# Layer 1's channel norm in blocks of two tiles, and level scores for the columns of right halves only

**Profiler page.** How to read it: one execution, slowest core, us unless ns; L and a number is a source line. 1 busy time by engine, 2 the same in 40 slices (tenths; PEclk the granted TensorE clock), 3 DMA queues, 4 the chain that set the end, 5 groups by cost and what they waited for, 6 DMA issues and landing times.

```text
span 2751.0 us, 54739 instructions
## 1 busy us (share of the span) xinstructions
PE 2619.3 (95%) x22336; PEld 2451.8 (89%) x22336; DVE 1578.9 (57%) x2323; ACT 982.1 (36%) x1079; POOL 314.5 (11%) x283
## 2 busy tenths in 40 slices
PE   6699989999999999999999999988999999999998
PEld 3289878989999999999999998887999999999998
DVE  2356444455445545545556889985665564554554
ACT  1133324332322323323344454444433333333333
POOL 1102042100000000000021334531100000000000
PEclk9599999999999999999999999999999999999999
DMA  9977877979999999999755445453565565555553
GB/s 326 346 233 232 275 242 240 302 245 304 296 296 297 297 295 296 299 304 295 252 176 165 141 159 172 133 171 123 153 183 175 177 183 176 177 181 180 175 180 108
DMA packets 589981, 616.17 MB, mean 224 GB/s; under 512 B 10431, under 2 KB 584093, under 8 KB 589313
## 3 DMA queue, kind: packets, MB, share of 16 engines
q1 hardware_dynamic: 583154, 591.70, 68.8%
q0 software_dynamic: 6720, 22.96, 2.7%
HBM read 602.77 MB, written 13.26 MB: 224 GB/s over the span
## 4 chain that ended last, share of the span: by engine, by line
PE 84%; DVE 8%; DMA 5%; ACT 2%; issue 1%; POOL 0%; SPq 0%; DVEq 0%; ACTq 0%; POOLq 0%
PE ps L788 25%; PE ps L789 24%; PE ps L790 24%; PE pm L846 5%; DMA araw_first<-in_w_ada 3%; DMA out_new_gla_sample<-st 1%; PE pm L861 1%; DVE z L2172 1%; PE pm L954 1%; DVE w_lo L1712 1%; DVE acc L2172 1%; PE ps L846 1%; DVE st L2016 0%; ACT w_hi L1296 0%; DMA raw<-in_ev_w_in 0%
## 5 line engine op out<-in xcount | busy, mean ns | idle before, releaser
L1712 DVE TENSOR_TENSOR w_lo<-raw,w_hi 128x1024 fp32r<-128x1024 f32 x705 | 879.4, 1249 | 957.7 <-ACT w_hi L1296 956.4
L1296 ACT ACTIVATE w_hi<-raw 128x1024 fp32r<-128x1024 f32 x736 | 778.3, 1059 | 1545.2 <-PE ps L790 1485.4
L788 PE MATMUL ps<-h_hi,w_hi 128*128 128x264 f32 x3840 | 1123.9, 293 | 26.5 <-DVE w_lo L1712 12.4
L789 PE MATMUL ps<-h_lo,w_hi 128*128 128x264 f32 x3840 | 1102.4, 287 | 0.0
L790 PE MATMUL ps<-h_hi,w_lo 128*128 128x264 f32 x3840 | 1101.3, 287 | 0.0
L788 PEld LDWEIGHTS ps<-h_hi,w_hi 128*128 128x128 f32 x3840 | 733.8, 191 | 60.7 <-issue 42.7
L789 PEld LDWEIGHTS ps<-h_lo,w_hi 128*128 128x128 f32 x3840 | 732.7, 191 | 0.6
L790 PEld LDWEIGHTS ps<-h_hi,w_lo 128*128 128x128 f32 x3840 | 732.5, 191 | 0.0
L788 PE MATMUL ps<-f_hi,w_hi 128*128 128x264 f32 x2048 | 587.5, 287 | 0.0
L789 PE MATMUL ps<-f_lo,w_hi 128*128 128x264 f32 x2048 | 583.7, 285 | 0.0
L790 PE MATMUL ps<-f_hi,w_lo 128*128 128x264 f32 x2048 | 583.0, 285 | 0.0
(11 more groups left out here) (305 smaller groups left out, 1463.5 us busy)
## 6 DMA issues: line engine op xcount, KB each, us to landing
araw<-in_w_ada SPq DMA_DIRECT2D x160, 1024.0 KB, 9.2
raw<-in_mlp_w_up SPq DMA_DIRECT2D x128, 1024.0 KB, 5.8
raw<-in_mlp_w_down SPq DMA_DIRECT2D x128, 1024.0 KB, 5.6
raw<-in_od_w_in SPq DMA_DIRECT2D x48, 1024.0 KB, 5.2
araw_first<-in_w_ada SPq DMA_DIRECT2D x32, 1024.0 KB, 10.0
raw<-in_ev_w_in SPq DMA_DIRECT2D x32, 1024.0 KB, 5.9
raw<-in_ev_w_out SPq DMA_DIRECT2D x16, 1024.0 KB, 5.8
raw<-in_od_w_out SPq DMA_DIRECT2D x16, 1024.0 KB, 5.6
```

Of the source, the lines that this page charges most:

```text
L788: nc.tensor.matmul(acc, w_hi[:, slot, cols], xh[:, k, :], start=(k == 0), stop=False)
L789: nc.tensor.matmul(acc, w_hi[:, slot, cols], xl[:, k, :], start=False, stop=False)
L1296: nc.scalar.activation(w_hi[:, u, :], raw[:, p, u, :], ACT.Copy).then_inc(hi_ready, 1)
L1712: nc.vector.tensor_tensor(w_lo[:, p, u, :], raw[:, p, u, :], w_hi[:, u, :].bitcast(F32), ALU.subtract).then_inc(lo_ready, 1)
```

**Timings so far.**

| what | value |
|---|---|
| median of 3 runs | 2753.38 us (2752.88 to 2753.43) |
| profiled execution | 2752.86 us, span 2751.0 us |
| TensorE matmul busy | 2619.3 us (95%), 22336 instructions |
| VectorE busy | 1578.9 us (57%) |
| ScalarE busy | 982.1 us (36%) |
| chain that ended last, by engine | PE 84%, DVE 8%, DMA 5%, ACT 2% |
| granted TensorE clock, 1860 to 1870 us | 1.00 |
| granted TensorE clock, 1880 to 1884 us | 0.50 |

**Computes.**

```python
def gated_linear_recurrence(q, k, v, log_a, s0):      # layer 0: 4 heads; layer 1: 8 heads; key width 128
    ...
    scores = jnp.einsum('bhtd,bhtsd,bhsd->bhts', qc, decay, kc)   # decayed, causal
    ...

def layer_norm(x, g, b):
    mu = jnp.mean(x, axis=-1, keepdims=True)
    var = jnp.mean(jnp.square(x - mu), axis=-1, keepdims=True)
    return (x - mu) * lax.rsqrt(var + EPS) * g + b

def odd_mixer(h, ...):                                 # layer 1
    z = h @ w_in                                       # 2048 -> 6144
    ...
    cv = lax.conv_general_dilated(...)                 # depthwise, 31 taps, 1024 channels
    cv = jax.nn.silu(layer_norm(cv + conv_b, ln_g, ln_b))
    y = jnp.concatenate([o, cv], axis=-1) @ w_out      # 2048 -> 2048
    return y, ...
```

**Modification.** Two parts. From level 1 on, the score matmuls take as moving operand, and write, only the columns of right halves: of each run of 2w positions (w = 1, 2, ... 64) the second w, so 64 columns out of 128. The predicated copy goes over the same columns with the mask cut in the same way. Second, the norm of layer 1: the scaling, SiLU, rounding and low part are done in four blocks of two tiles where there were two of four; TensorE waits within a unit for each block; the sums of squares come after three of the v = 0 units and not four; and the split of the weights of the v = 1 halves, which stood behind the norm on ScalarE and VectorE, is put between its steps.

```diff
@@ -401,6 +401,11 @@
             v = t.rearrange("p h (n s w) -> p h n s w", s=2, w=w)
             return v[:, :, :, 0, :], v[:, :, :, 1, :]
 
+        def right_half(t, lv):
+
+
+            return t.rearrange("p (n s w) -> p n s w", s=2, w=1 << lv)[:, :, 1, :]
+
         def kv_bank(q, h):
 
             dv = HEADS[q]["dv"]
@@ -950,9 +955,13 @@
                         pe.wait_ge(sc_taken, SETS * q + i)
                         lhs = rhs = [[fac[:, (i - 1) % 2, h, c * CH:(c + 1) * CH] for h in range(HG)] for c in range(NCH)]
                     for c in range(NCH):
+                        dst = pm[:, c, :].rearrange("p (h t) -> p h t", h=HG)
                         for h in range(HG):
-                            last = nc.tensor.matmul(pm[:, c, h * CH:(h + 1) * CH], lhs[c][h], rhs[c][h],
-                                                    start=True, stop=True)
+                            if i == 0:
+                                last = nc.tensor.matmul(dst[:, h, :], lhs[c][h], rhs[c][h], start=True, stop=True)
+                            else:
+                                last = nc.tensor.matmul(right_half(dst[:, h, :], i - 1), lhs[c][h], right_half(rhs[c][h], i - 1),
+                                                        start=True, stop=True)
                     last.then_inc(sc_psum, 1)
                     yield
                     if i in hd["turns"]:
@@ -1123,7 +1132,14 @@
 
             def mix_wait(n):
 
-                return lambda u, kk: None if kk else pe.wait_ge(mix_ready, 4 * n + u + 1)
+
+                def ready(u, kk):
+                    if n == 0 or u < 2:
+                        if kk == 0:
+                            pe.wait_ge(mix_ready, 4 * n + u + 1)
+                    elif kk % 2 == 0:
+                        pe.wait_ge(mix_ready, 2 * u + 3 + kk // 2)
+                return ready
 
             pe.wait_ge(pool_taken, 4)
             gemm(8, G0["out0"], h_hi, h_lo, mix_wait(0), norm=1, a0=ADA_OUT0)
@@ -1253,7 +1269,7 @@
                         pe.wait_ge(conv_step, 1 + 8 * (TAPS + 1))
                         pe.wait_ge(cv_done, 4)
                         ln_sums(3, (6, 7), 40).then_inc(ln_psum, 1)
-                    if v == 0 and u == 3:
+                    if v == 0 and u == 2:
                         pe.wait_ge(ors_ready, 8)
                         for j in range(2):
                             pe.wait_ge(ln_sq, j + 1)
@@ -1668,20 +1684,23 @@
             for i in range(2):
                 act.wait_ge(ln_cent, i + 1)
                 nc.scalar.activation(z[:, 32 + 4 * i:36 + 4 * i, :], z[:, 40 + 4 * i:44 + 4 * i, :], ACT.Square).then_inc(ln_sq, 1)
+            g4 = G0["out1"]
+            hi(g4 + 1, 0, 1)
+            hi(g4 + 1, 1, 1)
             act.wait_ge(ln_psum, 2)
             step(nc.scalar.activation(lnv[:, :], pm[:, 0, 0:T], ACT.Ln, bias=eps_t[:, :], scale=1.0 / 1024))
             nc.scalar.activation(rstd[:, :], lnv[:, :], ACT.Exp, scale=-0.5).then_inc(ln_rstd, 1)
-            for i in range(2):
+            for i in range(4):
                 act.wait_ge(ln_done, i + 1)
-                for j in range(4 * i, 4 * i + 4):
+                for j in range(2 * i, 2 * i + 2):
                     g_, b_ = VB["od_ln_g"] + j, VB["od_ln_b"] + j
                     last = nc.scalar.activation(z[:, 40 + j, :], z[:, 40 + j, :], ACT.Silu, bias=vb[:, b_:b_ + 1], scale=vb[:, g_:g_ + 1])
                 last.then_inc(cv_ready, 1)
                 act.wait_ge(cv_ready, i + 1)
-                nc.scalar.activation(h_hi[:, 8 + 4 * i:12 + 4 * i, :], z[:, 40 + 4 * i:44 + 4 * i, :], ACT.Copy).then_inc(mix_hi, 1)
+                nc.scalar.activation(h_hi[:, 8 + 2 * i:10 + 2 * i, :], z[:, 40 + 2 * i:42 + 2 * i, :], ACT.Copy).then_inc(mix_hi, 1)
+                if i % 2:
+                    hi(g4 + 1, 2 + i // 2, 1)
             act.preload_act_table_set("natural_log_exp_and_others")
-            g4 = G0["out1"]
-            split(g4 + 1, 1)
             split(g4 + 2, 0)
             for i in range(2):
                 square(3)(i, i)
@@ -1949,8 +1968,9 @@
                             last = nc.vector.tensor_tensor(scores[:, c, :, :], prod,
                                                            ident[:, :].unsqueeze(1).broadcast_to([P, HG, CH]), ALU.mult)
                         else:
-                            last = nc.vector.copy_predicated(scores[:, c, :, :],
-                                                             masks[:, i - 1, :].unsqueeze(1).broadcast_to([P, HG, CH]), prod)
+                            w = 1 << (i - 1)
+                            mask = right_half(masks[:, i - 1, :], i - 1).unsqueeze(1).broadcast_to([P, HG, CH // (2 * w), w])
+                            last = nc.vector.copy_predicated(halves(scores[:, c, :, :], w)[1], mask, halves(prod, w)[1])
                     last.then_inc(sc_taken, 1)
 
                 if q == 0:
@@ -2024,11 +2044,11 @@
                 turned8 = pm[:, 0, 0:dv].rearrange("p (m h n) -> p m h n", h=HG, n=CP)[:, :, :, 0:NS]
                 nc.vector.tensor_copy(z[:, zv:zv + nv, TP:T].rearrange("p (h m) b -> p m h b", h=HG), turned8).then_inc(o8_taken, 1)
 
-            def mix_low(n, batches):
+            def mix_low(n, batches, tiles=4):
                 for i, (dst, src) in enumerate(batches):
                     dve.wait_ge(mix_hi, n + i + 1)
-                    nc.vector.tensor_tensor(h_lo[:, dst:dst + 4, :], z[:, src:src + 4, :],
-                                            h_hi[:, dst:dst + 4, :].bitcast(F32), ALU.subtract).then_inc(mix_ready, 1)
+                    nc.vector.tensor_tensor(h_lo[:, dst:dst + tiles, :], z[:, src:src + tiles, :],
+                                            h_hi[:, dst:dst + tiles, :].bitcast(F32), ALU.subtract).then_inc(mix_ready, 1)
 
             def mixer0():
 
@@ -2300,16 +2320,20 @@
             for i in range(2):
                 cvz = z[:, 40 + 4 * i:44 + 4 * i, :]
                 nc.vector.tensor_tensor(cvz, cvz, mean[:, :].unsqueeze(1).broadcast_to([P, 4, T]), ALU.subtract).then_inc(ln_cent, 1)
+            n4 = G0["out1"]
+            lo(n4 + 1, 0, 1)
+            lo(n4 + 1, 1, 1)
             dve.wait_ge(ln_rstd, 1)
             dve.wait_ge(ln_cent, 2)
-            for i in range(2):
-                cvz = z[:, 40 + 4 * i:44 + 4 * i, :]
-                nc.vector.tensor_tensor(cvz, cvz, rstd[:, :].unsqueeze(1).broadcast_to([P, 4, T]), ALU.mult).then_inc(ln_done, 1)
-            mix_low(6, [(8, 40), (12, 44)])
-            n4 = G0["out1"]
+            for i in range(4):
+                cvz = z[:, 40 + 2 * i:42 + 2 * i, :]
+                nc.vector.tensor_tensor(cvz, cvz, rstd[:, :].unsqueeze(1).broadcast_to([P, 2, T]), ALU.mult).then_inc(ln_done, 1)
+            for i in range(4):
+                mix_low(6 + i, [(8 + 2 * i, 40 + 2 * i)], 2)
+                if i % 2:
+                    lo(n4 + 1, 2 + i // 2, 1)
             dve.wait_ge(mod_ready, 96)
             gains(3, 1, VA["norm_mlp"] + KT, SC2)
-            split(n4 + 1, 1)
             evac = res_evac(40, 1, G1)
             for u in range(NU):
                 lo(n4 + 2, u, 0)
```

**Predicted.** TensorE, busy for 95% of the span, was taken to bound the kernel. Scores 14 us and norm 9 us made 23 us off 2753.4: 2730 us, 8 times in 10 between 2721 and 2741.

**After the run.** Run time stayed within half a per cent, down by 0.34%.

| | before | after |
|---|---|---|
| median of 8 runs | 2754.23 us (2752.88 to 2758.87) | 2746.58 us (2740.36 to 2748.62) |
| ratio, after to before | | 0.9966, 95% interval 0.9955 to 0.9977 |
| profiled execution | 2752.86 us, span 2751.0 us | 2747.80 us, span 2746.0 us |
| TensorE matmul busy | 2619.3 us | 2623.0 us |
| VectorE busy | 1578.9 us | 1567.1 us |

The kernel became faster by 0.34%, some 9 us by the ratio. 23 us had been forecast, and the time lies above the range of 2721 to 2741 us.

The account below looks back on a forecast made before the run.

Parts of the forecast that it names:

- 14 us from shorter score matmuls: Scores: 64 instead of 128 moving columns take 0.066 us a record, 0.050 us less, over 336 records; 14 us counted.
- a possible floor: Score matmuls: the full 128x128 weight load may limit so short a matmul, so the gain lies between 6 and 17 us.
- 0.3 us less each forecast: Scores: the 42 predicated copies of 0.73 us shrink by perhaps 0.3 us each.
- VectorE was not the limit: Scores: shorter copies relieve VectorE, which is not on the path; TensorE, busy for 95% of the span, bounds the kernel.
- 9 us forecast: Norm of layer 1: 7.6 us from v = 1 units ending earlier plus 1.4 us from the clock, summed to 9 us.
- The inverse deviation was to come 1.4 us earlier: Norm: squares' sums move up but wait for ScalarE's squares; inverse deviation 1.4 us earlier, at about 1869.7 us.
- The first product, put 3.7 us behind the inverse deviation: Norm: after two tiles' steps the first v = 1 product comes at about 1873.4 us, not 1882.5.
- the four v = 1 units were given 13.3 us: Norm: with ScalarE's waits of some 3 us, four v = 1 units end near 1886.7 us, not 1894.3: 7.6 us gained.
- a credit of 1.4 us: Norm: 1.4 us more gained because the shorter waits should not drop the clock to half.
- The strongest way to a slower kernel: Runs of one or two columns slow copies and matmuls; copies at 1.5 us each give about 2765 us; slower 0.03.

**Why the prediction was close on the norm and wrong on the time.**

The measured gain is the norm's, and the score part, which was to bring more than half of the forecast, brought none: with the norm part alone the kernel took 0.9956 of the time before (0.9941 to 0.9971), with the score part alone 0.9994 (0.9984 to 1.0004), with both 0.9966 (0.9955 to 0.9977).

The cause: a float32 score matmul with 128 stationary columns is paced by the load of those columns, at 0.107 us a record, whether 128, 64 or 16 columns stream behind it. The runs show that the stationary side sets the pace; that it is its load rests on the load's price, worked out below.

**The step that failed: 14 us from shorter score matmuls.** The prediction drew a line through the paces at 264 and 128 moving columns and went down it to 0.066 us a record at 64. It named the weight load as a possible floor, but let even a low gain be 6 us, which means a floor of 0.098 us. The floor was already the pace, and the term, 14 us, measured nothing. The paces before, read from the modelled end of the last record, were also a little high: by the start of the next matmul 128 columns take 0.106 to 0.111 us, not 0.116. Sixteen records with 128 stationary columns take 1.70 us up to the next matmul with 128 moving columns, 1.71 us with 64 and 1.71 us with 16. Only with 64 stationary and 64 moving columns do they take 1.08 us, and with 64 stationary and 128 moving ones 1.89 us. Load and streaming overlap, and the pace goes with the longer; for a 128x128 float32 block the load is 0.107 us and the streaming no longer than that. With 64 stationary columns the pace is some 0.012 us above the estimate for the longer side, which stays open.

The load could have been priced from the trace of the kernel before, which has two widths of plain float32 loads:

```profile
L846 PEld LDWEIGHTS pm<-araw,c_pad x2560: 106/110/178, 124.1 to 1352.7; 128*32 128x32 f32 x197
...
L954 PEld LDWEIGHTS pm<-fac x336: 186/192/192, 215.6 to 1746.2; 128*128 128x128 f32 x168
```

The medians are 110 ns for 32 columns and 192 ns for 128, so (192 - 110) / 96 = 0.85 ns a column, and 128 columns come to an estimated 0.109 us: the whole pace, without anything streamed. In the kernel with 64 stationary and 64 moving columns the median load is 138 ns, near the same line. The Trainium skill, page "TensorE: Matmul & The Clock Gate", section "LDWEIGHTS (loading the stationary operand)", puts a load at its columns divided by 1.2, in ns. By that, an estimate, 128 columns take 107 ns and 64 take 53 ns; the 0.107 us a record with 16 moving columns agrees, and with 64 stationary columns the measured 0.067 us is 0.014 us above the page's load. No run here tests the page's statement that the row count does not matter.

**The copies: 0.3 us less each forecast, worth nothing on the path.** 30 of the 42 went from 0.73 us to between 0.42 and 0.44 us, and the 12 in runs of one or two columns did not get shorter (0.72 to 0.82 us). Together the copies lost 9 us of VectorE's time where 12.6 us were forecast. That VectorE was not the limit held: its busy time fell by 12 us in all, and the kernel with the score part alone did not move.

**The norm: 9 us forecast, 9.7 us in the traces, by terms that missed.** From the mean on ScalarE to the last scaling of the next norm the kernel took 117.9 us and takes 108.2 us; in all five kernels with the new norm it is 108.1 to 108.4 us, and with the score part alone it is 118.5 us. The wait for the weights' low part, 12.37 us, became one of 2.04 us for the first normed tiles. The mechanism is the one forecast, but not its sizes. That the sum fits so well is luck, as two of the misses cancel:

- The inverse deviation was to come 1.4 us earlier. Counted from the mean it is complete after 7.7 us, where it took 1871.12 - 1860.78 = 10.3 us: 2.6 us earlier.
- The first product, put 3.7 us behind the inverse deviation, starts 1878.30 - 1874.32 = 3.98 us behind it. From the mean it comes 10.0 us earlier, where 9.1 us were forecast. By the traces 2.6 us of this are the earlier sums, 2.0 us the smaller blocks (the first low part ends 3.84 us behind the inverse deviation and ended 5.84 us behind it), and 5.4 us the weight split, for which TensorE had waited that much longer than for the tiles. No run has these three apart, so the shares are read from the traces and not shown by an experiment.
- Behind the first product the four v = 1 units were given 13.3 us, 1.5 us over full clock, for waits on the later blocks; against that stood a credit of 1.4 us, because the clock would not fall to half as before. No wait came and no credit either: the units take 13.3 us, and took 13.1 us. The clock rows, two before and one after, show why:

```profile
1880.00:1884.00 4.00, 1.48 (x6) 1.48 (x7) 3.04 (x5) 3.97 (x5) 0.00 (x0) 0.50 0.00 0
1884.00:1888.00 4.00, 4.00 (x29) 4.00 (x29) 1.87 (x2) 0.94 (x1) 0.00 (x0) 0.83 0.00 0
...
1878.00:1890.00 12.00, 11.70 (x83) 11.73 (x84) 8.15 (x13) 10.58 (x14) 0.00 (x0) 0.86 0.46 148
```

The third number from the end of each row is the granted clock. Before, the clock was at half mostly while TensorE stood still, and TensorE worked at half clock from 1882.5 to 1885.4 us, 2.9 us. After, a mean of 0.86 over 12 us is 3.4 us at half clock, all of it work. The half-clock time got shorter, and what it cost did not.

**What the prediction did not have.** In the profiled run the norm began 5.8 us later than before, nearly all of it lost between 1606 and 1696 us. TensorE had stood 4.5 us (1.4 before) for a weight's low part on GpSimd, which had waited 6.04 us (3.50 before) for a state store to land and only then could load the next state and compute; the clock was 0.50 for some 6.8 us behind it. With the norm part alone the wait for GpSimd was 1.2 us and the span was 2740.6 us; with the score part alone it was 4.6 us. In three further kernels, with the whole change but fewer stationary columns, fewer moving ones or both, it was 0.9 to 2.0 us. Whether it follows from the change or from chance stays open. The whole change's eight runs lie at 2740.4 and 2740.9 us and then from 2745.2 to 2748.6 us, and the profiled one, of 2747.8 us, is of the upper group, so the loss may be in some executions and not in others; no trace of a short one shows it. The timed interval of the score part alone leaves room for a cost of 1.1 us at most. Whether the 0.1% between the norm part alone and the whole change is real stays open, as the intervals overlap; in profiles taken once, one late landing moves the span by as much.

**The strongest way to a slower kernel** was that runs of one or two columns would slow copies and matmuls. For the copies half of it came: in such runs 256 columns took 0.72 to 0.82 us, as long as 512 took before and 1.8 times what 256 took in longer runs, but not the 1.5 us a copy that the slower time of 2765 us needed. For the matmuls it did not: strided moving operands ran at 0.067 us a record once the load was short, in runs of one column as in longer ones.

**What to carry to other kernels.**

Before cutting the moving columns of a matmul, price its weight load from two load widths in the trace: where the load of the stationary tile already takes as long as the streaming, as here, nothing is won until the stationary side shrinks too. Two points on a line of durations show the limit that held at both points and nothing of the next one. A median over operations of unlike strides hides the slow ones. And work that has its inputs (here the split of the next weights) belongs ahead of a chain of dependent steps on its engine, not behind it: 10.3 of 12.4 us of TensorE's idleness went by that reordering, the earlier sums and the smaller blocks together, of which the traces give the reordering about half.

**What the runs showed of the hardware that was not expected.**

A plain float32 128x128 block with 128, 64 or 16 moving columns costs the same 0.107 us a record, and 64 stationary with 128 moving columns even 0.118 us. Predicated copies of 256 columns from PSUM took 0.43 us in runs of 4 to 64 columns and 0.72 to 0.82 us in runs of one or two. One TensorE wait of 4.5 us, behind a wait of GpSimd for a state store that was 2.5 us longer than before, was followed by 6.8 us at a granted clock of 0.50, and the kernel, 0.4 us late ahead of it, was 6.35 us late behind it, so a small slip in a transfer cost more than itself.
